# A two-layer hybrid decoder on eight cores: the order of GpSimd's pair sums, the group at which the samples' states begin, and a semaphore for the scan's mask

**Trace summary.** The page is one execution under the profiler, slowest core; times in us unless marked ns, Lnnn a source line. Parts: engine busy times, 40 slices in busy tenths (PEclk is TensorE's granted clock), DMA queues, the critical chain, the costliest instruction groups (busy, mean ns, idle before and its releaser), DMA issues.

```text
span 1609.1 us, 25308 instructions; the slowest of 8 cores (1603.7 to 1609.1 us)
## 1 busy us (share of the span) xinstructions
PE 1519.9 (94%) x8592; PEld 721.6 (45%) x8592; DVE 792.4 (49%) x1237; ACT 645.5 (40%) x1072; POOL 260.1 (16%) x266
## 2 busy tenths in 40 slices
PE   4899988998999999999999999998999999999993
PEld 1345544443444444444444345443444444444441
DVE  2465655569424443342367755669334433431547
ACT  2356674136930301303675322247811301304665
POOL 1100111456000000000244000064000000000342
PEclk9999999999999999999999999999999999999996
DMA  9323014896331232033006000090333033000012
GB/s 141 61 79 53 1 53 165 239 246 104 53 53 17 37 53 46 8 53 53 1 1 106 1 1 5 4 157 1 53 53 52 2 53 53 1 1 1 27 79 112
DMA packets 36030, 91.74 MB, mean 57 GB/s; under 512 B 2976, under 2 KB 5664, under 8 KB 33856
## 3 DMA queue, kind: packets, MB, share of 16 engines
q0 software_dynamic: 27760, 54.69, 21.3%
q1 hardware_dynamic: 8144, 35.43, 6.1%
HBM read 127.10 MB, written 17.70 MB: 90 GB/s over the span
## 4 chain that ended last, share of the span: by engine, by line
PE 84%; DVE 4%; issue 4%; ACT 3%; DMA 2%; POOL 1%; DVEq 0%; ACTq 0%; POOLq 0%
PE pb L551 67%; PE pb L403 4%; PE pb L467 3%; DMA ring<-gla_w_in 2%; PE pb L393 2%; PE pb L556 2%; PE pb L509 2%; DVE xf L1068 1%; PE pb L605 1%; PE pb L603 1%; ACT xb L775 1%; DVE xf L1077 1%; PE pb L363 0%; PE pb L516 0%; PE pb L366 0%
## 5 line engine op out<-in xcount | busy, mean ns | idle before, releaser
L551 PE MATMUL pb<-xb,ring 128*128 128x512 bf16 x2816 | 615.3, 380 | 4.8 <-DVE hq L1141 4.5
L551 PE MATMUL pb<-hq,ring 128*128 128x512 bf16 x2560 | 562.8, 379 | 0.0
L551 PEld LDWEIGHTS pb<-xb,ring 128*128 128x128 bf16 x2816 | 274.8, 98 | 335.7 <-issue 9.0
L551 PEld LDWEIGHTS pb<-hq,ring 128*128 128x128 bf16 x2560 | 249.5, 98 | 298.0 <-issue 0.3
L1108 DVE TENSOR_TENSOR xf<-xf,pb 128x512 f32<-128x512 f32 x198 | 135.7, 686 | 237.0 <-PE pb L551 232.2
L814 ACT ACTIVATE sqt<-pb 128x512 f32<-128x512 f32 x132 | 78.9, 598 | 376.5 <-PE pb L551 368.9
L1094 DVE SCALAR_TENSOR_TENSOR hq<-pb,sqt 128x512 bf16<-128x512 f32 x132 | 91.3, 692 | 140.2 <-ACT sqt L814 140.2
L1235 POOL TENSOR_TENSOR xb<-xf 128x512 bf16<-128x512 f32 x64 | 85.0, 1328 | 326.1 <-DVE xf L1108 262.3
L1112 DVE SCALAR_TENSOR_TENSOR xf<-xf,prx,pb 128x512 f32<-128x512 f32 x96 | 71.4, 745 | 132.6 <-PE pb L551 132.6
L803 ACT ACTIVATE sqt<-pb 128x512 f32<-128x512 f32 x132 | 77.3, 586 | 137.8 <-PE pb L551 136.4
L1077 DVE TENSOR_TENSOR xf<-xf,rst 128x512 f32<-128x512 f32 x128 | 108.5, 851 | 1.6 <-ACT rst L765 1.6
(11 more groups left out here) (185 smaller groups left out, 1116.7 us busy)
## 6 DMA issues: line engine op xcount, KB each, us to landing
ring<-mlp_w_up POOLq DMA_DIRECT2D x8, 2048.0 KB, 17.1
ring<-mlp_w_down POOLq DMA_DIRECT2D x8, 2048.0 KB, 16.0
S<-sg SPq DMA_DIRECT2D x16, 512.0 KB, 6.8
xf<-xt SPq DMA_DIRECT2D x4, 2048.0 KB, 14.6
gs<-S SPq DMA_DIRECT2D x16, 512.0 KB, 9.5
yt<-xf SPq DMA_DIRECT2D x8, 1024.0 KB, 3.9
ring<-conv_w_in POOLq DMA_DIRECT2D x3, 2048.0 KB, 15.5
xb<-xt POOLq DMA_DIRECT2D x4, 1024.0 KB, 12.2
```

The costliest lines, as they stand in the source:

```text
L551: ins = pe.matmul(pb[b][:, :], lhsT=wts(name)[:, c, m * 128:(m + 1) * 128], rhs=src[:, c, :], start=(c == 0), stop=(c == NCH - 1))
```

**Old kernel.**

| what | value |
| --- | --- |
| time, median of 3 runs | 1609.78 us (1608.66 to 1610.08) |
| the profiled execution's own time | 1610.14 us |
| its span, slowest core | 1609.1 us (cores 1603.7 to 1609.1) |
| TensorE (PE) busy | 1519.9 us, 94% |
| VectorE (DVE), ScalarE (ACT), GpSimd (POOL) busy | 792.4, 645.5, 260.1 us |
| chain that ended last | PE 84%, DVE 4%, issue 4%, ACT 3%, DMA 2%, POOL 1% |
| first matmul; end of the chain's transfer of projection weights | 21.09 us; 43.94 us |
| POOL adding pairs of z (L1235), of squares (L1244) | 64 x 1328 ns, 64 x 1402 ns |

**Reference program.**

```python
def gla_mixer(x, s0, ...):            # layer 0; 4 heads, dk 128, dv 256, chunked
    q, k, v, r, gl = split(x @ w_in)
    g = log_sigmoid(gl @ w_gate_up + b_gate) / 16
    # S_t = diag(exp(g_t)) S_{t-1} + k_t^T v_t ;  o_t = q_t S_t
    o, s = gla_core(q, k, v, g, s0)
    o = rms_norm(o) * norm_g * silu(r)
    return o @ w_o, s
def conv_mixer(x, buf, ...):          # layer 1
    bg, cg, h = split(x @ w_in)
    return (bg * conv3(buf, cg * h)) @ w_out, last_two_rows
def mlp(x, w_up, w_down):
    return square(relu(x @ w_up)) @ w_down
for i in range(2):
    x = layer_norm(ALPHA * x + mixer(x))   # normalisation 0 (after wo), 2 (after co)
    x = layer_norm(ALPHA * x + mlp(x))     # normalisation 1, 3 (after the last down slab)
```

**Change tried.** GpSimd adds a pair's squares ahead of the pair's z. The first matmuls of the samples' states move from group 17 to 19, and the states themselves spread over groups 19 to 31 instead of 18 to 31. The scan's mask `scf` gets a semaphore `s_scf` of its own, and its conversion moves from VectorE's start to just ahead of the first scan.

```diff
+    s_scf, s_scm = sig("s_scf"), sig("s_scm")
...
-        seq_at.setdefault(18 + s * 14 // 16, []).append(s)
+        seq_at.setdefault(19 + s * 13 // 16, []).append(s)
...
-            if g == 17:
+            if g == 19:
                 pe.wait_ge(*s_sT.got("s"))
                 pe.wait_ge(*s_vA.got(SMP))
                 pe.wait_ge(*s_vD.got(SMP))
...
-        dve.tensor_copy(out=scanm[:], in_=scf[:])
         dve.tensor_copy(out=idb[:], in_=xbid[:]).then_inc(*s_idb.tick())
...
                     gi = 4 * u + k - 1
+                    if gi == 0:
+                        dve.wait_ge(*s_scf.got())
+                        dve.tensor_copy(out=scanm[:], in_=scf[:]).then_inc(*s_scm.tick())
+                        dve.wait_ge(*s_scm.got())
                     dve.wait_ge(*s_sp.got(gi))
...
                 elif m % 2:
-                    pool.tensor_tensor(out=xb[t][:, m // 2, :], in0=xf[t][:, m - 1, :], in1=xf[t][:, m, :],
-                                       op=ALU.add).then_inc(*s_zb.tick(ln, t, m))
                     if m >= 4:
                         pool.wait_ge(*s_stat.got(ln, t, m - 4))
...
                     pool.wait_ge(*s_zsq.got(ln, t, m))
                     pool.tensor_tensor(out=zsq[m // 2 % 2][:, :], in0=zsqf[t][0][:, :], in1=zsqf[t][1][:, :],
                                        op=ALU.add).then_inc(*s_zsp.tick(ln, t, m))
+                    pool.tensor_tensor(out=xb[t][:, m // 2, :], in0=xf[t][:, m - 1, :], in1=xf[t][:, m, :],
+                                       op=ALU.add).then_inc(*s_zb.tick(ln, t, m))
...
-        sp.dma_start(out=scf[:], in_=cst_d[:, C_SCAN:C_SCAN + 512]).then_inc(*s_cst.tick(by=16))
+        sp.dma_start(out=scf[:], in_=cst_d[:, C_SCAN:C_SCAN + 512]).then_inc(*s_scf.tick(by=16))
```

**Forecast.** TensorE was taken as nearly always busy where the change acts, so its waits count. States -4.8, start +0.5 and pairs +7.8 sum to +3.5 us, giving 1613.3 us, range 1604 to 1618.

**Effect.** Slower: a run takes 0.94% more time than it did.

The changed kernel takes 1623.97 us (median, least 1622.84) beside 1609.22 us of the kernel before: ratio 1.0094, 95% interval 1.008 to 1.0108, +15 us. Measured again beside the kernel before on another occasion it took 1620.7 us against 1609.03: ratio 1.0078 (1.0061 to 1.0094).

A forecast was written before the change was run, and what follows sets the result against it.

The forecast's parts named there:

- The term for the order of the sums: Normalisation pairs: at a tile's last pair the sum of z, needed first by TensorE, becomes GpSimd's last; +7.8 us.
- its premise that VectorE's part stays as it is: Last pair of a tile: VectorE, busy without a gap, can't bring z earlier; earlier wins are waited for again.
- six places: Five crowded tiles of the first and third normalisation (+6.5 us) and the kernel's end, at 1.3 us each.
- The other side: Pairs: last z comes early enough, most of 11.1 us waiting for squares goes; about 1599 us, chance of faster 0.25.
- The states' term: Samples' states: starting two groups later fills TensorE's 3.92 us wait and avoids the 3.03 us group; -4.8 us.
- The mask's term: Kernel start: TensorE begins earlier, but the next weights land at 43.9 us regardless; 0 to 1 us lost.

**Why the prediction was wrong.**

It forecast slower, 1613.3 us in a range of 1604 to 1618, and the time is 1624. The direction held, and so did the terms for the states and the mask. The term for the order of the sums, +7.8 us, was too small by half: the order alone costs 14.5 us. It was 1.3 us for each of six places, for a sum of z that is finished later; the step that failed is its premise that VectorE's part stays as it is, "busy without a gap there, can't bring z earlier".

**The main cause** is GpSimd's order. Squares first, z second, changed alone, makes the kernel 0.95% slower (interval 0.75 to 1.15%), more than the whole change on the same occasion (0.78%), in which the states give some back. Changed only at each tile's last pair it costs 0.36% (0.21 to 0.51), only at the three pairs ahead of it 0.50% (0.32 to 0.68). So there are two mechanisms of like size, the late sum of z and a slower VectorE, and the prediction priced the first alone.

**The one that was seen: the sum of z is now the last thing that TensorE needs.** At a tile's last pair TensorE does four matmuls on the sums of z ahead of the one on the squares. In the third tile of the first normalisation, the way from the start of the last chunk's z on VectorE to TensorE's matmul on the squares used to take 4.10 us (380.12 to 384.22 us); it takes 5.96 us after the change (377.27 to 383.23). Of these 1.86 us, 0.72 is the clock: the four matmuls take 1.58 us up to the next one instead of 0.86, at a low granted clock. Columns: stretch, length, busy time of PE, PEld, DVE, ACT, POOL, granted clock, DMA share, GB/s:

```profile
379.60:381.60 2.00, 0.00 (x0) 0.00 (x0) 2.00 (x3) 1.33 (x2) 1.90 (x2) 1.00 1.08 168
381.65:383.30 1.65, 1.65 (x5) 0.62 (x6) 1.00 (x2) 0.56 (x1) 0.00 (x0) 0.53 0.90 168
383.40:387.80 4.40, 4.35 (x17) 1.78 (x16) 3.14 (x6) 2.87 (x5) 2.50 (x2) 0.80 0.19 37
```

TensorE stands in the first stretch, is granted 0.53 of full speed in the next, near the lower of its levels (1.2 of 2.4 GHz), and 0.80 in the third. The prediction put 1.3 us on each tile for this; 1.14 without the clock is close.

The clock's 0.72 us is not part of the cost here. With the order changed alone the same place had a full clock, and the four matmuls took 0.86 us up to the next one:

```profile
384.89 1.02 PE L603 MATMUL pb<-xb,ones_ln 128*128 128x512 bf16 x4 [2.10 <-POOL xb L1244]
...
385.75 0.38 PE L605 MATMUL pb<-zsq,ones_ln 128*128 128x512 bf16 x1
```

Even so the way from the first tile's sums of z to the last tile's in this normalisation was 57.70 us, as with the whole change (51.65 before). Where the clock was low, VectorE's next multiplication came later, clear of GpSimd's addition, and took 0.70 us; where it was full, 1.40.

**The one that was missed: VectorE can't bring z earlier, but it can bring it later.** The prediction took the time of the last z as fixed. From the matmul on the last tile's squares to the start of the last z it was 13.59 us (366.53 to 380.12); it is 15.07 us after the change (362.20 to 377.27). These 1.48 us and the 1.14 above make the 2.6 us by which this tile takes longer (20.30 us instead of 17.69 from the sums of z of the tile before to its own). From 1.5 us behind that matmul on, VectorE works without a gap, on three operations in turn: z (it reads PSUM), the subtraction of the mean (PSUM), and the multiplication with the rstd (two tensors in SBUF). The first two take 0.67 to 0.68 us in both traces; the third is held while GpSimd adds. Before, in that tile:

```profile
366.53 0.38 PE L605 MATMUL pb<-zsq,ones_ln 128*128 128x512 bf16 x1
...
369.24 0.69 DVE L1077 TENSOR_TENSOR xf<-xf,rst 128x512 f32<-128x512 f32 x1
...
374.64 1.19 DVE L1077 TENSOR_TENSOR xf<-xf,rst 128x512 f32<-128x512 f32 x1
...
376.58 1.28 POOL L1235 TENSOR_TENSOR xb<-xf 128x512 bf16<-128x512 f32 x1 [1.30 <-DVE xf L1110]
...
376.95 1.45 DVE L1077 TENSOR_TENSOR xf<-xf,rst 128x512 f32<-128x512 f32 x1
...
377.81 1.72 POOL L1244 TENSOR_TENSOR zsq<-zsqf,zsqf 128x512 bf16<-128x512 f32 x1
...
380.12 0.68 DVE L1110 SCALAR_TENSOR_TENSOR xf<-xf,pb 128x512 f32<-128x512 f32 x1
...
384.22 0.38 PE L605 MATMUL pb<-zsq,ones_ln 128*128 128x512 bf16 x1
```

After the change, the same tile:

```profile
362.20 0.38 PE L606 MATMUL pb<-zsq,ones_ln 128*128 128x512 bf16 x1
...
364.86 1.40 DVE L1081 TENSOR_TENSOR xf<-xf,rst 128x512 f32<-128x512 f32 x1
...
370.98 1.66 DVE L1081 TENSOR_TENSOR xf<-xf,rst 128x512 f32<-128x512 f32 x1
...
373.76 0.68 DVE L1081 TENSOR_TENSOR xf<-xf,rst 128x512 f32<-128x512 f32 x1
...
374.16 1.41 POOL L1246 TENSOR_TENSOR zsq<-zsqf,zsqf 128x512 bf16<-128x512 f32 x1 [2.07 <-ACT zsqf L831]
...
375.53 1.26 POOL L1248 TENSOR_TENSOR xb<-xf 128x512 bf16<-128x512 f32 x1
375.56 1.79 DVE L1081 TENSOR_TENSOR xf<-xf,rst 128x512 f32<-128x512 f32 x1
...
377.27 0.68 DVE L1114 SCALAR_TENSOR_TENSOR xf<-xf,pb 128x512 f32<-128x512 f32 x1
...
383.23 0.63 PE L606 MATMUL pb<-zsq,ones_ln 128*128 128x512 bf16 x1
```

Six multiplications lie in the stretch, three of them short (0.68 us) in both traces. The other three take 1.40, 1.66 and 1.79 us, where they took 0.69, 1.19 and 1.45 before: 1.52 us more, nearly all of the 1.48 us by which the last z is later. A held one ends about 0.55 us behind the end of GpSimd's addition (376.95 + 1.45 = 378.40 behind 377.86 before, 375.56 + 1.79 = 377.35 behind 376.79 after). So it goes for all of the changed kernel's single multiplications above 0.9 us: there are 32, and each ends 0.54 to 0.56 us behind the end of an addition. Before there were 32 as well (31 ended so), but they took 1.34 us on average instead of 1.55: not more of them are held, each is held longer. GpSimd loses too: before the change the squares' addition behind the held multiplication (377.81) took 1.72 us instead of 1.27. The Trainium skill says on its page "SBUF — State Buffer", section "SBUF: two separate sides", that VectorE and GpSimd share one pair of ports by an exclusive lock, which a VectorE operation with two SBUF inputs takes for its whole length; both traces agree, by the numbers above and by the operations on PSUM, which stay at 0.68 us.

The order matters for it since with z first, GpSimd begins as soon as z is there, and the multiplication that follows falls between its two additions. With the squares first GpSimd waits 0.8 us for ScalarE's square, one multiplication slips in ahead of it, and z's addition follows at once, because its inputs have long been there: the next multiplication meets the start of that addition and waits for nearly all of it. Once, ahead of these lines, a multiplication began in the first of the two additions and was held through both:

```profile
353.97 1.28 POOL L1246 TENSOR_TENSOR zsq<-zsqf,zsqf 128x512 bf16<-128x512 f32 x1
354.87 2.17 DVE L1081 TENSOR_TENSOR xf<-xf,rst 128x512 f32<-128x512 f32 x1
355.21 1.27 POOL L1248 TENSOR_TENSOR xb<-xf 128x512 bf16<-128x512 f32 x1
```

Why GpSimd gets the ports there and not VectorE is read from these lines and was not tried apart. What was tried is the effect: with the order changed at the three earlier pairs alone, the multiplication's mean rose from 851 to 908 ns, as with the whole change (904); with the last pair alone it was 840.

**Six places were counted, there are eight.** The tiles t 1 to 3 of the first and third normalisation, and the last tile of the second and fourth: 1.1 to 2.6 us each, 16.7 us in all in these two traces, against five at 1.3 and the end at 1.3. Eight at 1.3 would have been 10.4. The end costs 2.6 us, twice its price, and 2.2 of them are there with the order changed at the last pair alone.

**The earlier squares bring little.** The other side, that most of the 11.1 us of waits for squares would go, did not come: 6.8 us are left with the change, and 15.4 with the earlier pairs changed alone. The order does bring the sum sooner, but VectorE brings z later by nearly as much. For the longest of these waits in the tile above, TensorE's matmul started 3.78 us behind the start of the pair's last z (371.65 to 375.43), and after the change 3.01 us (367.99 to 371.00). That z itself started 5.12 us behind the matmul on the last tile's squares, and after the change 5.79, because of the multiplication that takes 1.40 us instead of 0.69:

```profile
371.65 0.67 DVE L1110 SCALAR_TENSOR_TENSOR xf<-xf,pb 128x512 f32<-128x512 f32 x1
...
375.43 0.38 PE L605 MATMUL pb<-zsq,ones_ln 128*128 128x512 bf16 x1 [1.40 <-POOL zsq L1244]
```

```profile
367.99 0.68 DVE L1114 SCALAR_TENSOR_TENSOR xf<-xf,pb 128x512 f32<-128x512 f32 x1
...
371.00 0.38 PE L606 MATMUL pb<-zsq,ones_ln 128*128 128x512 bf16 x1 [1.30 <-POOL zsq L1246]
```

**The states' term was right:** -4.8 us forecast. With the later states alone the kernel took 1604.31 us against 1609.03, -4.7 us by the medians (the interval of the ratio, 0.9954 to 1.0018, doesn't exclude no change), and the wait of 3.92 us shrank to 0.47 and 0.22. With all three parts no group takes 3.03 us behind it.

**The mask's term fits:** 0 to +1 forecast; with the mask's semaphore alone the kernel took 1610.53 us, +1.5 us, ratio 1.0009 (0.9999 to 1.0019). TensorE begins 2.4 us earlier and waits for the next weights.

**What to carry to other kernels.**

When an engine's two results go to one consumer, finish first the one that the consumer needs first and does more work on; a wait that the trace puts on the other result can hang on an input that comes late to both. Before reordering GpSimd's work, look at what VectorE does beside it: here, with operations with two SBUF inputs on the path, the placing of GpSimd's additions set VectorE's speed, and additions back to back held a multiplication for longer. Take neither engine's finishing times as fixed when the other one's order changes.

**What was not expected of the hardware.**

An operation of 0.68 us on VectorE took up to 2.17 us beside GpSimd's additions, though GpSimd was busy for only 16% of the span before the change. TensorE's granted clock fell to 0.53 after a wait of 2.05 us at one tile; before the change, a wait of 3.92 us was followed by 0.59 over 4.15 us. With the order changed alone, the corresponding wait of 2.10 us was followed by the four matmuls in 1.02 us at a full clock, and in the changed kernel's own trace waits of 2.05 us (at 871.28) and 2.67 us (at 1127.03) left the clock at 1.00, so a wait of that length doesn't always cost the clock.
